# Eight-core decoder layer: query split, key and value units, last convolution and halo norms rescheduled

## The diff under test

- `snew`: the two lower parts of the query are written by VectorE straight into rows 32 to 95 of `q3`; two transfers and the tile `qlow[1]` go.
- `kunits` skips one call after each `snew` (`hold`), when the new group is the next one. Key units: two at every step of the query and key passes (before: one and two in turn; in the first key pass one), one at the value steps but the last. With that 10 of 99 units are left for the GLU, by the program's order; before, 20.
- Value units: at every other step of the last key pass, none in phase 0 of the GLU, and beside the slots of the later phases only in phase 3; one more before each of the later gates.
- `v_pass`: the slot comes before the `pv` of the step before.
- Even core: the last convolution comes behind gate 2, not gate 1; the layer-norm statistics are taken in three places behind gates 4, 5 and 6, not at once behind gate 3. Both roles: convolution 4 a step later in GLU phase 3.
- Odd core: the squares of the first nine tiles go to a junk tile, `norm_a` runs two tiles and `norm_b` one tile ahead of the transposes; the row outputs of the GLU come a step later.
- Even core: input tiles 2 and 3 wait for weight parts 2 and 3, not 1 and 2.

```diff
--- before.py
+++ after.py
@@ -374,6 +374,7 @@
         xb = [af(P + f, 2048, 'xb') for f in (16384, 18432, 4096, 6144)]
         hb = [ab(P + f, 1024, 'hb') for f in (8224, 9248, 12288, 13312)]
         gbc0 = af(P + 20480, 2048, 'gbc0')
+        junk0 = ab(P + 2816, 1024, 'junk0')
         grow = af(P, 2048, 'grow')[0:1, :]
         vraw = v3(af(P + 2048, 384, 'vraw'), 3)
         mst = v3(af(P + 2432, 384, 'mst'), 3)
@@ -454,7 +455,7 @@
         S.dma('sp', vraw, io['vecs'].rearrange("(a p) c -> p a c", p=128))
         S.dma('sp', mst, io['masks'])
     else:
-        wtok.update({2: t_[1], 3: t_[2], 4: t_[3]})
+        wtok.update({2: t_[2], 3: t_[3]})
     S.op('dve', lambda e: e.memset(eps_norm, NORM_EPS))
     S.op('dve', lambda e: e.memset(eps_ln, LN_EPS))
     S.op('dve', lambda e: e.memset(onesf, 1.0))
@@ -488,7 +489,7 @@
 
     def norm_a(i):
         np_, src, dst, s_ = parts_of(i)
-        out_ = dst if H else junk0[0:np_, :]
+        out_ = dst if i > 8 else junk0[0:np_, :]
         S.op('act', lambda e: e.activation(out=out_, in_=src, func=AF.Square, accum_out=s_[0]))
         S.op('act', lambda e: e.activation(out=s_[1], in_=s_[0], func=AF.Ln, scale=1.0 / D, bias=eps_norm[0:np_, :]))
         S.op('act', lambda e: e.activation(out=s_[2], in_=s_[1], func=AF.Exp, scale=-0.5))
@@ -695,9 +696,9 @@
                 S.op('act', lambda e: e.copy(out=st_, in_=PS[b][:, :]))
                 for sp_, dr in rows:
                     S.dma('sp', io['vp'][g][dr, :], st_[sp_, :])
+            slot(i)
             if i > 0:
                 pv(i - 1)
-            slot(i)
         done(('p', O3 + 512 * g))
         return lambda: pv(n_ - 1)
 
@@ -841,7 +842,7 @@
             nmajor = ph == 3
             if nmajor:
                 seq = [(ti, n4) for n4 in range(2) for ti in range(3)]
-                before, behind = {(2, 1): 6}, {(0, 0): 4, (0, 1): 5}
+                before, behind = {(2, 1): 6}, {(1, 0): 4, (0, 1): 5}
             else:
                 seq = [(ti, n4) for ti in range(3) for n4 in range(2)]
                 before, behind = ({(2, 1): 2 * ph - 1}, {(1, 1): 2 * ph - 2}) if ph else ({}, {})
@@ -944,10 +945,9 @@
             d_ = uP[0][0:32, :]
             S.op('dve', lambda e: e.tensor_tensor(out=d_, in0=sqkv[0:32, :], in1=q3[g][0:32, :], op=ALU.subtract))
             S.op('dve', lambda e: e.tensor_copy(out=qlow[0][0:32, :], in_=d_))
-            S.dma('sp', q3[g][32:64, :], qlow[0][0:32, :])
+            S.op('dve', lambda e: e.tensor_copy(out=q3[g][32:64, :], in_=qlow[0][0:32, :]))
             S.op('dve', lambda e: e.tensor_tensor(out=d_, in0=d_, in1=qlow[0][0:32, :], op=ALU.subtract))
-            S.op('dve', lambda e: e.tensor_copy(out=qlow[1][0:32, :], in_=d_))
-            S.dma('sp', q3[g][64:96, :], qlow[1][0:32, :])
+            S.op('dve', lambda e: e.tensor_copy(out=q3[g][64:96, :], in_=d_))
             S.dma('sp', bass.AP(sqd[g].tensor, 0, [[512, 8], [4096, 4], [1, 512]]), sqkv[0:32, :], writes=[('sq', g, 0)])
             for j in (1, 2):
                 S.dma('sp', sqd[g][32 * j:32 * j + 32, :], sqkv[32 * j:32 * j + 32, :], writes=[('sq', g, j)])
@@ -956,6 +956,7 @@
             if g == 0:
                 done(('p', O1))
             have[g] = True
+            ks['hold'] = 1
 
         have = [False] * 3
         bat, kun = [], []
@@ -969,7 +970,7 @@
                 kun += [(len(bat) - 1, g, s, i, (s - ss[0]) if g == 0 else (i - ii[0])) for s in ss for i in ii]
             bat.append((g, None, None))
             kun.append((len(bat) - 1, g, None, None, 0))
-        ks = {'load': 0, 'do': 0}
+        ks = {'load': 0, 'do': 0, 'hold': 0}
         vs = {'load': 0, 'mm': 0, 'slot': 0}
         edone = [None] * 3
 
@@ -1026,6 +1027,10 @@
         def kunits(n, banks):
             while more:
                 more.pop()()
+            if ks['hold'] and ks['do'] < len(kun) and kun[ks['do']][1] == sum(have) - 1:
+                ks['hold'] -= 1
+                kfetch()
+                return
             for _ in range(n):
                 if ks['do'] >= len(kun):
                     return
@@ -1102,6 +1107,7 @@
     if H:
         halo = [9]
         hold = []
+        stale = []
 
         def tr(i, bank=6):
             T(i, 0, bank)
@@ -1111,24 +1117,31 @@
             setup_rest()
             glu_start()
 
+        norm(0)
+        norm_a(1)
+
         def pre(ph, ti):
             if ph:
                 return
-            i = 3 * ti
-            norm(i)
-            norm(i + 1)
-            tr(i, 6)
-            norm(i + 2)
-            tr(i + 1, 4)
-            tr(i + 2, 6)
+            for i in range(3 * ti, 3 * ti + 3):
+                if i + 2 < 9:
+                    norm_a(i + 2)
+                if i + 1 < 9:
+                    norm_b(i + 1)
+                tr(i, 6 - 2 * (i % 2))
             if ti == 2:
                 load(1, after=[xtok[8]])
                 load(2, after=[xtok[9]])
 
         def half(ph, ti, n4):
-            flush()
+            pass
 
         def slot(ph, ti, n4):
+            new = later[:]
+            del later[:]
+            while stale:
+                stale.pop(0)()
+            stale.extend(new)
             if n4 and (ph in (1, 2) or (ph == 0 and ti == 2)):
                 if hold:
                     tr(hold.pop(0))
@@ -1207,41 +1221,43 @@
                 S.dma('act', io['convs'][:, 0:26, :], io['state'].rearrange("(s r) c -> s r c", r=30)[:, 4:30, :])
         tail = q_pass(0, nothing, nothing, pre0)
 
-        def slot_k(g, n):
+        def slot_k(g, every):
             def f(i):
-                if i == 4:
-                    kfetch()
-                if g == 0 and i < 6:
+                if g == 0 and i < 4:
                     if i == 1:
                         S.op('pe', lambda e: e.matmul(PS[7][:, 0:128], lhsT=identb, rhs=zb, start=True, stop=False))
-                    if i == 3:
+                        kfetch()
+                    if i == 2:
                         snew(0)
                     return
-                kunits(n[i % 2], (4, 5, 6))
-                vunits()
+                kunits(2, (4, 5, 6))
+                if i % every == 0:
+                    vunits()
             return f
 
-        def slot_q(g, n):
+        def slot_q(g):
             def f(j):
                 if j == 6:
                     snew(g)
                     return
-                kunits(n[j % 2], (4, 5, 6))
+                kunits(2, (4, 5, 6))
                 vunits()
             return f
 
-        def slot_v(n):
+        def slot_v(every):
             def f(i):
-                kunits(n, (2,))
-                vunits()
+                if i < 7:
+                    kunits(1, (2,))
+                if i % every == 0:
+                    vunits()
             return f
-        tail = k_pass(0, tail, slot_k(0, (1, 1)))
+        tail = k_pass(0, tail, slot_k(0, 1))
         tail = v_pass(0, tail, slot_v(1), lambda i: kunits(1, (2,)))
-        tail = q_pass(1, tail, slot_q(1, (1, 2)))
-        tail = k_pass(1, tail, slot_k(1, (1, 2)))
+        tail = q_pass(1, tail, slot_q(1))
+        tail = k_pass(1, tail, slot_k(1, 1))
         tail = v_pass(1, tail, slot_v(1))
-        tail = q_pass(2, tail, slot_q(2, (1, 2)))
-        tail = k_pass(2, tail, slot_k(2, (1, 2)))
+        tail = q_pass(2, tail, slot_q(2))
+        tail = k_pass(2, tail, slot_k(2, 2))
         tail = v_pass(2, tail, slot_v(1))
 
         def mid():
@@ -1257,7 +1273,7 @@
             if (ph, ti, n4) == (0, 2, 0):
                 prompt_norm(2)
                 prompt_norm(3)
-            if ph >= 2 and n4 == 0:
+            if ph == 3 and n4 == 0:
                 vunits()
 
         def slot(ph, ti, n4):
@@ -1265,7 +1281,8 @@
             if (ph, ti, n4) == (0, 2, 0):
                 prompt_norm(0)
                 prompt_norm(1)
-            vunits()
+            if ph:
+                vunits()
         glu(nothing, mid, slot, half)
         assert ks['do'] == len(kun)
 
@@ -1346,34 +1363,36 @@
         prompt_norm(2)
         prompt_norm(3)
     else:
+        def stats_of(ci):
+            stat_mm(ci, 4)
+            stat_ev(ci, 4)
+            ln_rstd(*TGN[ci])
+
         vunits()
         gate(0)
         flush()
         vunits()
         gate(1)
+        vunits()
+        gate(2)
         conv_all(7)
         w2_load(0)
         w2_load(1)
         vunits()
-        gate(2)
-        vunits()
         gate(3)
-        for ci in range(3):
-            stat_mm(ci, 4)
-            stat_ev(ci, 4)
-            ln_rstd(*TGN[ci])
-            if ci == 0:
-                ln_apply(0, range(0, 2))
         vunits()
         gate(4)
+        stats_of(0)
+        ln_apply(0, range(0, 2))
         vunits()
-        ln_apply(0, range(2, 5))
         gate(5)
         while vs['mm'] < len(bat):
             vunits()
-        ln_apply(0, range(5, 8))
+        ln_apply(0, range(2, 8))
+        stats_of(1)
         gate(6)
         sample_out()
```

(1 more changed line is left out.)

## The computation

```python
def decoder_layer(x, pos, u_past, attend, g_mix, w_in, b_glu, w_dw, b_dw, ln_g, ln_b,
                  w_pw, b_pw, w_o_att, w_out, g_ffn, w_gate, w_up, w_down):
    N, L, _ = x.shape
    h = rms_norm(x, g_mix)
    z = h @ w_in                                                   # (N, L, IN_COLS)
...
    glu = z[..., :o1] + b_glu
    u = glu[..., :D_CONV] * jax.nn.sigmoid(glu[..., D_CONV:])
    q = rope(z[..., o1:o2].reshape(N, L, N_HEADS, HEAD_DIM), pos)
    k = rope(z[..., o2:o3].reshape(N, L, N_HEADS, HEAD_DIM), pos)
    v = z[..., o3:o4].reshape(N, L, N_HEADS, HEAD_DIM)
    gate_conv = jax.nn.sigmoid(z[..., o4:o5])
    gate_attn = jax.nn.sigmoid(z[..., o5:])

    conv_out, new_conv = conv_branch(u, u_past, w_dw, b_dw, ln_g, ln_b, w_pw, b_pw)
    o_att, new_k, new_v = attend(q, k, v)
    attn_out = o_att.reshape(N, L, ATT_OUT) @ w_o_att

    x = x + (gate_conv * conv_out + gate_attn * attn_out) @ w_out
...
def dilated_sample(q, k_new, v_new, k_buf, v_buf, dil):
    # q, k_new, v_new: (DB, T, H, hd); k_buf, v_buf: (DB, Wb, H, hd) last Wb past rows
...
    s = jnp.einsum('bthd,btjhd->bthj', q, kg,
                   preferred_element_type=jnp.float32) * ATT_SCALE
...
    p = jnp.exp(s - m)
    den = jnp.sum(p, axis=-1)                                      # (DB, T, H)
    o = jnp.einsum('bthj,btjhd->bthd', p, vg.astype(jnp.float32)) / den[..., None]
```

## The kernel as it stood

| | before |
|---|---|
| median (lowest to highest) | 2000.55 us (2000.52 to 2003.84) |
| profiled execution, its own time / span of its slowest core | 2002.07 / 2000.5 us |
| spans of the even cores 0, 2, 4, 6 | 1998.6, 2000.5, 1996.4, 1995.4 us |
| spans of the odd cores 1, 3, 5, 7 | 1976.1, 1977.3, 1978.7, 1978.6 us |
| TensorE busy on core 2 / on core 1 | 1908.3 / 1910.2 us |
| VectorE busy on core 2 | 799.4 us |
| multiply / sum of a key unit on VectorE | 685 / 688 ns, 96 of each |
| 16 matmuls of one projection step, core 2 | 3.62 us |

### One profiled run, no edit

One profiled execution on the slowest core, in us unless ns is written; L12 is line 12 of the kernel. 1 busy time (PEld: TensorE's weight loads), 2 busy tenths in 40 slices (PEclk: granted clock), 3 DMA queues, 4 the chain that ended last, 5 costly groups with the idle time before them and its releaser, 6 DMA issues.

```text
span 2000.5 us, 32555 instructions; the slowest of 8 cores (1976.1 to 2000.5 us)
## 1 busy us (share of the span) xinstructions
PE 1908.3 (95%) x12474; PEld 1115.6 (56%) x12474; DVE 799.4 (40%) x1349; ACT 367.1 (18%) x681; POOL 152.2 (8%) x176
## 2 busy tenths in 40 slices
PE   5989998988989999999999999999999999999996
PEld 3544555655645666665456556565655656556653
DVE  4556766545545322223341432514234151432125
ACT  4321112322325322220240000000000000000023
POOL 1001100110110010010000000000000000000000
PEclk8999999999989999999999999999999999999998
DMA  9854866999874678459839999698987846455203
GB/s 239 135 110 70 175 130 156 202 220 198 143 125 64 101 101 116 80 105 260 127 83 174 150 162 163 106 180 122 162 120 101 98 63 80 77 85 75 53 25 151
DMA packets 218580, 254.38 MB, mean 127 GB/s; under 512 B 7536, under 2 KB 189488, under 8 KB 214404
## 3 DMA queue, kind: packets, MB, share of 16 engines
q0 software_dynamic: 193216, 137.77, 52.0%
q1 hardware_dynamic: 23357, 69.23, 10.9%
q10 hardware_dynamic: 1848, 45.22, 9.3%
HBM read 373.62 MB, written 60.83 MB: 217 GB/s over the span
## 4 chain that ended last, share of the span: by engine, by line
PE 89%; DMA 5%; DVE 2%; ACT 1%; issue 1%; SPq 0%; POOL 0%; DVEq 0%; POOLq 0%; ACTq 0%
PE ps L202 89%; DMA aW<-w_in 1%; DMA aKr<-ck 1%; DMA ubd<-aubb 1%; DVE auP L202 1%; DMA aq<-aqlow 1%; SPq L223 0%; DMA axb<-xown 0%; DMA aU<-ubd 0%; ACT L202 0%; DVE axacc L202 0%; ACT ajunk L202 0%; DVE aqlow L202 0%; DVE au L202 0%; DVE ahb L202 0%
## 5 line engine op out<-in xcount | busy, mean ns | idle before, releaser
L202 PE MATMUL ps<-amixT,aHW 128*128 128x352 bf16 x4224 | 632.0, 313 | 0.0
L202 PEld LDWEIGHTS ps<-amixT,aHW 128*128 128x128 bf16 x4224 | 413.2, 98 | 217.9 <-issue 0.2
L202 PE MATMUL ps<-ahT,aW 128*128 128x352 bf16 x2304 | 361.4, 315 | 1.8 <-DVE aubb L202 1.0
L202 PE MATMUL ps<-aHW,aaq 128*128 128x512 bf16 (+1 forms) x1584 | 318.2, 379 | 1.0 <-DVE axacc L202 0.3
L202 PE MATMUL ps<-aW,ahT 128*128 128x512 bf16 (+1 forms) x1296 | 281.0, 388 | 12.4 <-DMA aW<-w_in 6.2
L202 PEld LDWEIGHTS ps<-ahT,aW 128*128 128x128 bf16 x2304 | 224.8, 98 | 120.2 <-issue 2.1
L202 DVE TENSOR_TENSOR aaq<-ps,asgb 128x352 bf16<-128x352 f32 x132 | 69.3, 525 | 553.4 <-PE ps L202 553.4
L202 DVE TENSOR_TENSOR axacc<-ps,axacc 128x512 f32<-128x512 f32 x320 | 219.9, 691 | 66.4 <-PE ps L202 35.0
L202 PEld LDWEIGHTS ps<-aHW,aaq 128*128 128x128 bf16 (+1 forms) x1584 | 140.9, 98 | 176.0 <-issue 11.1
L202 ACT ACTIVATE asgb<-ps 128x352 f32<-128x352 f32 x132 | 61.2, 463 | 819.3 <-PE ps L202 819.3
L202 PEld LDWEIGHTS ps<-aW,ahT 128*128 128x128 bf16 (+1 forms) x1296 | 133.9, 112 | 139.1 <-issue 26.9
(11 more groups left out here) (156 smaller groups left out, 1085.1 us busy)
## 6 DMA issues: line engine op xcount, KB each, us to landing
aW<-w_in POOLq DMA_DIRECT2D x40, 1024.0 KB, 15.0
aHW<-w_gate POOLq DMA_DIRECT2D x22, 1024.0 KB, 14.5
aHW<-w_up POOLq DMA_DIRECT2D x22, 1024.0 KB, 21.3
aHW<-w_down POOLq DMA_DIRECT2D x22, 1024.0 KB, 14.7
aKr<-ck SPq DMA_DIRECT2D x36, 512.0 KB, 6.8
aVb<-cv POOLq DMA_DIRECT2D x36, 256.0 KB, 10.0
aU<-ubd SPq DMA_DIRECT2D x32, 258.0 KB, 7.0
axb<-xown SPq DMA_DIRECT2D x8, 1024.0 KB, 10.1
```

What stands on the lines that cost most here:

```text
L202: self.q[eng].append(lambda e: getattr(e, meth)(*a, **kw).then_inc(s, 1))
```

## On the chip

New time over old: 0.9915, so faster.

The kernel takes 1984.26 us (1982.38 to 1987.1) against 2000.99 us; the ratio is 0.9915, interval 0.9897 to 0.9932. So it is faster by 0.85%, and the time lies 12 us above the predicted 1972 us, 0.3 us over the upper end of the range. In some executions the cores of one die or of both show a lower granted clock and take longer; all times, ranges and ratios of this document leave them out. The cores say more than the time.

The account below looks back on a forecast made before the run. The even cores were taken to end last, core 2 at 2000.5 us, bound by TensorE's chain; 29 + 5 - 6 = 28 us off, with the odd cores ending lower near 1967 us, gave 1972 us, between 1957 and 1984 us.

Parts of the forecast that it names:

- The direction and the place of the gain: Even cores, first 620 us: what can be won is TensorE's gaps, 41.9 us of waits addressed on core 2.
- The removed waits: Core 2, first 620 us: 70% of 41.9 us of TensorE waits, 29 us, removed; some transfers only waited for elsewhere.
- The four waits named: TensorE on core 2: key units 19.2 us, rope evictions 10.2, last convolution's input 8.4, statistics 4.1; 41.9 us together.
- waits for rope evictions: Core 2: 10.2 us behind evictions queued on VectorE behind a key unit whose query parts are still in transfer.
- The clock: Three stretches on core 2 granted 0.94, 0.97 and 0.81: about 14 us lost, 5 us expected back.
- Two key units in every step: Even cores: VectorE 4.5 us a step against roughly 4.2 on TensorE, some 30 steps at 0.2 us, 6 us new.
- The sum for the even cores: Even cores: 29 us of waits plus 5 us of clock minus 6 us for key units, 28 us gained.
- The odd cores: Norms two tiles ahead take 8 to 12 us of 25.9 us of halo tile waits; end near 1967 us.
- The rival: VectorE holds query and key projection steps by over 1 us, value units shift waits; even cores stay 2002 us; slower 0.03.
- The rival that the odd cores did gain: From a follow-up: odd part gained 8 to 10 us, lost through shared memory; old program gives 1985 to 1990; no chance given.

## Looking back

### Why the prediction was right, and where it failed

**The outcome.** The kernel went from 2000.99 to 1984.26 us because the even cores, which ended last, became 33 us shorter by the median of their spans (1995.7 to 1963.0 us), and it stopped there because the odd cores, at 1977.6 us before, were not shortened (1979.8 us). The slowest core before was an even one, now it is an odd one, so only about 17 us of the even cores' gain reach the time.

**The direction and the place of the gain: right.** The forecast was that TensorE's waits in the first 620 us of the even cores would shrink. Undoing one part at a time, on the even spans: the query parts by transfer again cost 12.9 us, the key units placed as before (more of them in the GLU) 10.9 us, the last convolution and the statistics back 7.3 us. The sum, 31.1 us, is nearly the whole 32.7 us. That leaves little for the parts that no run undid alone: the value units' places in the GLU and the passes, the order in the value pass, the skipped step and the input tiles' gates.

**The removed waits: about right.** 70% of 41.9 us, 29 us, was forecast to go. The four waits named fell to 7.9 us, and some came back elsewhere, mostly in the head (the wait for normed tiles on core 2 rose from 10.3 to 14.7 us). All waits of TensorE fell from 76.0 to 47.7 us on core 2, by 28 us, and by 21 to 26 us on the other even cores. One reading in it was wrong: the forecast put all 10.2 us of waits for rope evictions down to query parts in transfer, but 4.4 us of them, at 111 us, stood behind a key unit that waited for the cached keys.

**The clock: mis-sized, too small.** 5 us were forecast. For the same matmuls TensorE was busy 1908.3 us before and 1895.7 us after on core 2, 12.6 us less, and 12 to 15 us less on the other even cores, at a mean granted clock of 0.983 or 0.984 before and 0.991 to 0.994 after. TensorE's idle time on core 2 fell by 26.7 us, and the two make up the whole fall of its span, 39.4 us. The forecast's way of weighing TensorE's busy time in a stretch with the missing clock would give some 21 us lost before and 2 us after between 100 and 620 us, more than the busy time shows; the mean of a stretch also counts low-clock time in which TensorE waits. No run sets the clock by itself, so that it made the matmuls shorter is read and not tested.

**Two key units in every step: no cost.** 6 us were charged for VectorE being slower than TensorE in such a step (4.5 against 4.2 us, some 30 steps; by these two numbers it would even be 9 us). On core 2 after, the first key pass runs at 4.11 us a step, without a wait:

```profile
102.29 0.60 PE L202 MATMUL ps<-aq,aidr 96*128 96x512 bf16 x2
106.40 0.60 PE L202 MATMUL ps<-aq,aidr 96*128 96x512 bf16 x2
```

VectorE's part of such a step, three rope operations of 0.29 us, one copy of 0.42 us and the four key operations, adds up to 4.03 us and just fits. TensorE waits only 0.5 us for key units between 100 and 160 us, and not at all between 160 and 400 us. The step that failed was taking 1.8 us for the rope and the copy, which measure 1.29 us. The sum for the even cores, 28 us, would have had to be 39 us for core 2 of the profiled execution; what it lacks is mostly the clock's share and this charge. By the median of the spans the even cores gained 33 us.

**The odd cores: the step that failed outright.** The forecast gave them 8 to 12 us from the norms running two tiles ahead, and an end at 1967 us. With their program wholly as before, the kernel took 1982.35 us, the same: their part of the change is worth nothing. A wait ahead of the transposes was moved behind them: the waits of core 1 for normed tiles fell from 25.9 to 11.0 us, and those for the transposed copies rose from 5.9 to 18.0 us, because the copies are queued on ScalarE and VectorE behind norms of tiles whose inputs land at 34 us and later, as they did before. The third projection step started at 66.81 us, against 65.62 us, and TensorE's idle time on the odd cores grew by about 3 us.

With the transposes put first, the first projection starts at 27.93 us instead of 40.42 us, and still the odd spans stay (1979.4 us): the transposes wait for norms again, 19.4 us, the third projection starts only at 69.73 us, and what idle time goes (2.0 to 5.3 us) is lost again in 2.9 to 5.7 us of longer busy time at a lower granted clock. With the row outputs of the GLU back in their old place too, the odd spans were 1975.4 us and the kernel took 1980.39 us. So the row outputs one step later cost 4 us there, but the waits only changed their names (51.4 and 51.0 us in all), and the cause of the 4 us stays open. Against the old program of the odd cores this best order is 2 us shorter (1977.7 to 1975.4 us), in executions that overlap, and it holds the later convolution as well. What would shorten the head was not tried; the traces show input tiles landing at 34 and 39 us, which points at their arrival and is not a test of it.

**The time.** That it came out 12 us above the forecast is the odd cores' doing alone: they ended at 1980 us and not at 1967 us. The even cores' larger gain changed nothing in it. So the time says little about the forecast for the even cores; their spans do.

**The rival.** That VectorE would hold the projection steps and keep the even cores at 2002 us found no support: TensorE's waits for key units fell from 19.2 to 2.4 us. The rival that the odd cores did gain and lost it to the even cores' traffic fell as well, since they span 1977.7 us with their old program beside the faster even cores.

### What to carry to other kernels

Where two kinds of cores run different programs, forecast each kind and take the larger: the slack to the second kind, here 18 us by the median spans (22 us between the slowest cores of the profiled execution), caps the gain. An instruction issued earlier in an in-order queue is also an instruction that others stand behind: ask what copy or eviction follows it, and when its own input lands. Waits that change their name gain nothing: add up the idle time and the busy time of TensorE before and after. And units of side work cost nothing as long as each step's VectorE instructions, added up one by one, stay under TensorE's step.

### What the runs showed of the hardware

Small copies within on-chip memory are slow by transfer: the 32 KB query parts took 6.7 us (median) from issue to landing before and 7.1 us with the transfer put back, against 0.28 us for VectorE's copy of the first part to other partitions. The Trainium skill gives in "DMA: Bandwidth & Descriptors", section "Anatomy of one DMA — SWDGE (gpsimd) path", a fixed cost of about 2.0 us for one issued from GpSimd; these were issued from SyncE while other transfers ran, a case that the figure doesn't cover, and took over three times that, so here the measurement decides.

The spans of one kind of cores can move with the other kind's program. With the same odd program as after, the odd spans were 1985.6 us with the key units as before (single executions from 1984.5 to 1986.4 us), against 1979.8 us after (1977.5 to 1983.4 us); with the query by transfer they were 1983.2 us (1982.8 to 1983.7 us), which is at the edge of the spread. With the old odd program they did not move: 1977.6 us beside the slower even cores and 1977.7 us beside the faster. Core 1 shows a wait there that it does not have after; between 250 and 1020 us, with the query by transfer:

```profile
PE ps L202 <- DVE boT L202: 4.1, 3, 1.5
```

that is the attention output, normed once its reciprocals have gone out and come back by transfer. What the cores share there was not found, and which transfers of the even cores meet them was not separated; the wait is only part of the difference in the key unit run (3.0 us of 5.8 us).
